# A DeltaNet and sparse-attention step on one core: the state recurrence of a head moved into the next head's stretch

## The chip, the cores and the metric

The kernel runs on one core of a Trainium2 chip. The metric is the device time of one execution in microseconds (us). The kernel before was timed three times: 3114.80, 3132.26 and 3139.53 us, so its median is 3132.26 us.

TensorE (PE) does the matmuls and, against an identity, the transposes. VectorE (DVE), ScalarE (ACT) and GpSimd (POOL) do elementwise work, and SyncE (SP) issues most of the DMAs. Each engine runs its own instructions strictly in the order in which they stand in the program. Engines meet only at semaphores: an instruction that waits holds up everything behind it on its own engine. PE writes into PSUM, which has 8 banks; the other engines read it from there.

## The reference, cut to what matters

One layer over 1024 prompt tokens and 128 sample tokens (8 streams of 16). Its input projection feeds two groups of 8 heads each. Group A is attention over selected keys. Group B is a gated DeltaNet; per head and per block of tokens it needs a triangular solve and then a recurrence over blocks:

```
m_mat = a_mat + eye                      # a_mat = strict lower (k*beta) k^T * decay
sol = triangular_solve(m_mat, [v*beta, k*beta*exp(gc)])
u, w = sol[..., :DV], sol[..., DV:]
def step(s, inp):                        # one block after another
    v_new = u_n - w_n @ s
    o = qg_n @ s + qk_n @ v_new
    s = s * exp(gl_n) + kd_n^T @ v_new
o_b = rmsnorm(o, gnorm_w) * silu(z_B)    # the output norm
```

For the prompt the state `s` starts at zero; for the samples it comes from an input. Both groups' outputs are concatenated and projected, and a residual and a final norm follow.

## The kernel before, in words

The kernel has six parts, one after the other: normalise the inputs, project them and select the keys, prepare tables, `run_heads`, attend the samples, and project out. The change touches only `run_heads` (lines 955 to 1709) and the order that it follows.

`run_heads` handles one head of each group at a time. The kernel works with 8 prompt tiles of 128 tokens and one tile of 128 sample tokens, all in float32. The work of a head is cut into named steps. A-steps are attention: `A_logits` (L1349), `A_bias` and `A_max` (DVE), `A_exp` (ACT), `A_turn_p` (transposes of the probabilities, L1365), `A_values` (L1374), `A_scale`, `A_turn_o`. D-steps are the DeltaNet: `D_keys` (POOL, L1157 to L1159: three products over a whole head), `D_turn` (L1393), `D_decay` and `D_gram` (L1403, L1409), `D_first`, 29 `D_level` steps that invert the triangular matrices by doubling (PE L1437, L1451, L1452; ACT copies WT; DVE updates TU, L1654; POOL masks Bm, L1168), `D_solve` (L1462), the sample steps, and per tile `D_read` (two matmuls with the state S, L1502 and L1505; then vn on DVE, L1679) and `D_state` (two matmuls with vn, L1510 and L1511; then S on DVE, L1685). N-steps turn and normalise the keys of the next head (`N_turn` L1330, `N_unit` L1609). P-steps are the output norm of the previous head: `P_norms` (DVE L1697, one multiplication of all of o, 128 x 1152) and `P_out` (L1526, L1704).

The order is one list of steps per head, made by `head_order` with `weave`, which spreads one list of steps evenly between the items of another. Every engine walks the same list and issues its own part of each step. So the list is the order of every engine at once. Before the change it is, per head: P of the previous head between the first D-steps; the grams with attention of tiles 0 to 2; the levels with attention of tile 3, and later with the N-steps and the sample steps; then solves, reads and states of this head, woven with attention of tiles 4 to 7.

SP issues the loads and stores in an order of its own (`head`), with waits. PSUM: banks 0 to 3 belong to the D-steps, 4 and 5 to the logits (5 also to `N_turn`), 6 to the transposed probabilities, 7 to values; the states write banks 0, 2 and 3.

Of the kernel before, what the change touches and what calls it, by code (L numbers as in the profile page):

```python
# [8 lines left out]
ACT = mybir.ActivationFunctionType  # L9
ALU = mybir.AluOpType  # L10
# [869 lines left out]
def weave(main, between):  # L880

    out, done = [], 0
    for i, step in enumerate(main):
        upto = (i + 1) * len(between) // len(main)
        out += [step] + between[done:upto]
        done = upto
    return out


def head_order(first, last):  # L890

    finish = [] if first else FINISH

    def score(t):
        return [("A_logits", t), ("A_bias", t), ("A_max", t), ("A_exp", t)]

    def attend(t, following):
        ahead = score(t + 1) if following else [None] * 4
        turn_o = ("A_turn_o", t - 1) if t not in (0, 4) else None
        turn_p2 = ("A_turn_p2", t) if t >= 4 else None
        steps = [ahead[0], ("A_turn_p", t), ahead[1], turn_p2, turn_o, ahead[2], ("A_values", t), ahead[3], ("A_scale", t)]
        return [step for step in steps if step]

    grams = [("D_decay", 0)]
    for t in range(1, TILES):
        grams += [("D_decay", t), ("D_gram", t - 1)]  # L910
    grams += [("D_gram", TILES - 1)]
    turns = [("D_gates", 0), ("D_keys", 0)] + [("D_turn", i) for i in range(5)]
    rows = [] if last else [("N_tails", 0)]
    early = attend(0, True) + attend(1, True) + attend(2, True)
    score0 = score(0)
    order = weave(turns, finish[:1] + score0)
    order += weave(grams[:7], finish[1:] + rows) + weave(grams[7:], early)
    order += [("D_first", g) for g in range(len(QUADS))]

    levels = [("D_level", s) for s in range(len(LEVEL_STEPS) + LAG)]  # L920
    split = len(levels) * 2 // 3
    fill = attend(3, False) + [("A_turn_o", 3)]
    turned = [] if last else [("N_turn", t) for t in range(TILES)] + NORMS[:2]
    levels = weave(levels[:split], fill) + weave(levels[split:], turned)

    s = LEVEL_STEPS.index((SAMPLE_LEVELS - 1, 4)) + LAG + 4
    for step, every in (("D_solve_sample", 0), ("D_sample_state", 2), ("D_sample_turn", 3), ("D_sample_new", 1), ("D_sample_out", 2)):
        s += every
        levels.insert(levels.index(("D_level", s)), (step, 0))
    order += levels  # L930

    rest = ([] if last else [("N_done", 0)]) + score(4)
    for t in range(4, NT):
        rest += attend(t, t + 1 < NT)
    rest += [("A_turn_o", NT - 1)]
    if not last:
        k = len(rest) * 3 // 4
        rest = weave(rest[:k], NORMS[2:]) + rest[k:]
    states = [("D_solve", 0)]
    for t in range(NT):  # L940
        states += [("D_read", t)] + ([("D_solve", t + 1)] if t + 1 < NT else []) + [("D_state", t), ("D_square", t - 1 if t else NT)]
    return order + weave(states, rest) + [("D_square", NT - 1)]


OUT_BANKS = (5, 7, 6)
# [9 lines left out]
def run_heads(nc, io, scratch, keep, ident, tails):  # L955

    with ExitStack() as ctx:
# [11 lines left out]
        qkT = sbt("qkT", [P, TILES, 2, P])  # L969
        ssq = sbt("ssq", [P, 3, TILES, 2])  # L970
        osq = sbt("osq", [P, 4, TILES])
        cur = sbt("cur", [P, GATES, TILES])
# [1220 lines left out]
```

## Time and profile before

| | |
|---|---|
| runs | 3114.80, 3132.26, 3139.53 us, median 3132.26 |
| the profiled execution | 3137.72 us, span 3136.0 us, mean granted clock 0.952 |
| PE busy | 2872.5 us, 92% of the span |
| DVE busy | 1442.0 us, 46% |
| ACT, POOL busy | 959.5 us, 851.1 us |
| `run_heads`, first POOL product to last store of mixB | 1798.56 to 2618.13 us |

The profile gives for an engine the time in which some instruction of it was in flight. Matmuls are pipelined: they follow each other faster than one of them lasts. A view by lines groups instructions of one source line; a view of windows gives the busy time of every engine in a stretch; a timeline shows instructions with the idle time before them in brackets, and what ended it. PE, DVE and ACT share nothing but the semaphores, so an idle time of PE matters wherever PE's order is the longest.

### The profile page before, as it was taken

What the parts mean: (1) busy time and instruction counts of PE and PEld (TensorE: products, weight loads), DVE (VectorE), ACT (ScalarE), POOL (GpSimd) and SP (SyncE); (2) the same over time, 40 slices, a digit from 0 to 9 for tenths busy, and PEclk for the clock granted to TensorE, in tenths of its full rate; (3) what the DMA queues carried; (4) which work ended last, traced back from release to release, by engine and by line L of the source; (5) the groups of instructions that cost most, each with busy time, mean ns of one, the idle gap of its engine ahead of it and who ended that gap; (6) DMA issues with size and microseconds to landing.
All of it is one profiled execution on the core that took longest, in us unless ns stands there. A gap on an engine that the chain in (4) does not pass through costs nothing. (4 is left out here: it accounts for less than half of the span.)

```text
span 3136.0 us, 43573 instructions
## 1 busy us (share of the span) xinstructions
PE 2872.5 (92%) x16275; PEld 2568.3 (82%) x16307; DVE 1442.0 (46%) x2735; ACT 959.5 (31%) x1922; POOL 851.1 (27%) x605
## 2 busy tenths in 40 slices
PE   4999999999999999999999498889888986799997
PEld 3899889889899898989999387678777874487876
DVE  7000010192286876757520166766676663325253
ACT  5111111232322322132211344554455433223221
POOL 6222112111112111111121233222322230255553
PEclk6999889999999998999999699999999996699999
DMA  3322212212122121212221411211122013446553
GB/s 124 76 76 75 66 55 63 63 53 66 56 62 63 55 73 43 75 49 82 60 64 57 168 33 44 74 51 53 44 73 74 15 44 87 163 149 231 172 184 127
DMA packets 249328, 254.37 MB, mean 81 GB/s; under 512 B 35896, under 2 KB 199264, under 8 KB 247888
## 3 DMA queue, kind: packets, MB, share of 16 engines
q1 hardware_dynamic: 237836, 208.43, 22.3%
q10 hardware_dynamic: 11360, 44.23, 3.5%
q8 instruction: 77, 1.26, 0.2%
q14 instruction: 55, 0.45, 0.0%
HBM read 190.11 MB, written 62.51 MB: 81 GB/s over the span
## 5 line engine op out<-in xcount | busy, mean ns | idle before, releaser
L492 PE MATMUL bank<-hH,wL 128*128 128x384 f32 (+1 forms) x2544 | 853.3, 335 | 15.0 <-POOL wL L338 15.0
L493 PE MATMUL bank<-hL,wH 128*128 128x384 f32 (+1 forms) x2544 | 851.8, 335 | 0.0
L494 PE MATMUL bank<-hH,wH 128*128 128x384 f32 (+1 forms) x2544 | 851.7, 335 | 0.0
L338 POOL TENSOR_TENSOR wL<-raw,wH 128x512 fp32r<-128x512 f32 (+1 forms) x244 | 316.3, 1296 | 1330.6 <-ACT wH L354 1330.6
L492 PEld LDWEIGHTS bank<-hH,wL 128*128 128x128 f32 (+1 forms) x2544 | 477.8, 188 | 19.3 <-POOL wL L338 15.3
L493 PEld LDWEIGHTS bank<-hL,wH 128*128 128x128 f32 (+1 forms) x2544 | 477.9, 188 | 0.9
L494 PEld LDWEIGHTS bank<-hH,wH 128*128 128x128 f32 (+1 forms) x2544 | 477.6, 188 | 0.8
L354 ACT ACTIVATE wH<-raw 128x512 fp32r<-128x512 f32 (+1 forms) x244 | 153.9, 631 | 912.4 <-PE bank L494 775.2
L2031 POOL TENSOR_TENSOR owL<-oraw,owH 128x2048 fp32r<-128x2048 f32 x48 | 224.1, 4670 | 258.6 <-ACT owH L2053 258.6
L2092 PE MATMUL ob<-owH,mL 128*128 128x512 f32 x576 | 226.7, 393 | 25.7 <-POOL owL L2031 25.7
L2093 PE MATMUL ob<-owL,mH 128*128 128x512 f32 x576 | 225.8, 392 | 0.0
L2094 PE MATMUL ob<-owH,mH 128*128 128x512 f32 x576 | 225.6, 392 | 0.0
L1168 POOL TENSOR_TENSOR Bm<-A,keep_level 128x512 f32<-128x512 f32 x168 | 171.2, 1047 | 168.4 <-DVE A L1630 89.8
L1654 DVE TENSOR_TENSOR TU<-TU,big 128x512 f32<-128x512 f32 (+1 forms) x216 | 133.5, 618 | 166.6 <-PE big L1452 166.6
L613 DVE TENSOR_SCALAR score<-relued,w_idx 128x512 f32<-128x512 f32 (+3 forms) x10 | 7.4, 739 | 383.1 <-ACT relued L422 382.7
L587 DVE MAX8 top<-score 128x8 f32<-128x1024 f32 (+6 forms) x200 | 175.3, 877 | 6.9
L588 DVE MATCH_REPLACE8 score<-top,score 128x1024 f32<-128x1024 f32 (+6 forms) x200 | 171.5, 858 | 0.0
L2053 ACT ACTIVATE owH<-oraw 128x2048 fp32r<-128x2048 f32 x48 | 91.8, 1913 | 231.5 <-PE ob L2094 220.3
L1452 PE MATMUL big<-WT,TU 128*128 128x128 f32 x816 | 152.8, 276 | 0.0
L2092 PEld LDWEIGHTS ob<-owH,mL 128*128 128x128 f32 x576 | 109.0, 189 | 51.7 <-issue 28.3
L1451 PE MATMUL big<-TU,WT 128*128 128x128 f32 x688 | 133.5, 276 | 0.0
L1437 PE MATMUL big<-TU,Bm 128*128 128x128 f32 x816 | 127.8, 279 | 5.9 <-POOL Bm L1168 5.9
(304 smaller groups left out, 4354.2 us busy)
## 6 DMA issues: line engine op xcount, KB each, us to landing
raw<-in_w_in SPq DMA_DIRECT2D x240, 256.0 KB, 2.8
oraw<-in_w_out SPq DMA_DIRECT2D x48, 1024.0 KB, 5.1
proj_scratch<-cbuf ACTq DMA_DIRECT2D x28, 576.0 KB, 2.8
proj_scratch<-region ACTq DMA_DIRECT2D x24, 576.0 KB, 3.1
y<-proj_scratch SPq DMA_DIRECT2D x24, 576.0 KB, 4.9
mraw<-mix_scratch SPq DMA_DIRECT2D x12, 768.0 KB, 5.5
x<-in_x_prompt SPq DMA_DIRECT2D x8, 1024.0 KB, 4.9
out_y_prompt<-yv ACTq DMA_DIRECT2D x16, 512.0 KB, 5.9
```

The source lines that it names most:

```text
L338: pool.tensor_tensor(wL[c % 2][:, :, 0:width], raw[c][:, :, 0:width], wH[c % 2][:, :, 0:width].bitcast(F32), ALU.subtract).then_inc(low_re ...
L354: nc.scalar.activation(wH[c % 2][:, :, 0:width], raw[c][:, :, 0:width], ACT.Copy).then_inc(high_ready, 1)
L492: pe.matmul(o, low, hH[:, kk, tok], start=first, stop=False)
L493: pe.matmul(o, high, hL[:, kk, tok], start=False, stop=False)
L494: last = pe.matmul(o, high, hH[:, kk, tok], start=False, stop=end)
L587: chain(V.max(top8[:, :], sc))
L588: chain(V.match_replace(out=sc, in_to_replace=top8[:, :], in_values=sc, imm_value=TAKEN))
L1168: pool.tensor_tensor(Bm[m % 2][:, lo:hi, :], A[:, lo:hi, :], K["level"][:, m, :].unsqueeze(1).to_broadcast([P, n, P]), ALU.mult).then_inc( ...
L2031: pool.tensor_tensor(wL[n % 2][:, :, :], raw[n % 2][:, :, :], wH[n % 2][:, :, :].bitcast(F32), ALU.subtract).then_inc(low_ready, 1)
L2092: pe.matmul(o, mL[:, kk, a], wH[n % 2][:, k, :], start=first, stop=False)
L2093: pe.matmul(o, mH[:, kk, a], wL[n % 2][:, k, :], start=False, stop=False)
L2094: last = pe.matmul(o, mH[:, kk, a], wH[n % 2][:, k, :], start=False, stop=end)
```

## The change

The list of steps of a segment is made by `segment_order(h)`. It gives each step a position between 0 and 84 and sorts by it; `spread` puts a list of steps evenly between two positions. There are 9 segments for 8 heads:

- The samples' steps, reads and states of a head are renamed E and run in the next segment, at positions 2 to 22 (samples) and 24 to 66 (reads and states), beside the grams and the levels of the next head. The output norm P of that head follows at 68 to 80. Segment 0 has no E and P, and a ninth segment has only E and P.
- The N-steps move from the levels' end to positions 10 to 33 (`N_turn`) and 38 to 58 (norms).
- Attention is spread over the whole segment. Logits of more than 512 keys are made in two pieces, both in bank 4.
- What one head's E needs while the next head's D runs is kept twice: `kd`, `qkd`, `egl`; `qkT` has three slots.
- PSUM: `N_tails`, `N_turn` and `A_turn_p` share bank 6, numbered through by one pair of semaphores, `six_turned` and `six_out`. Everything of E and P uses bank 5. `D_solve` alternates between banks 0 and 1.
- The first tile's read is left out, since the state is zero there, and S and o are copied from PSUM. The scaling of O1 by the gate moves from ACT to DVE. The gates are no longer copied into `cur`. `vmask` has a buffer of its own and is made in two halves.
- On SP, `load_qa` of the next head now stands behind `store_mixb` of the previous one.

```diff
-def head_order(first, last):
...
+def segment_order(h):
...
+    track = []
+    if h < H:
...
+        track += [(81, ("D_solve_sample", 0))]
+        track += spread([("D_keys", 0)] + [("D_turn", i) for i in range(5)], 0, 8)
+        track += spread(grams, 9, 27) + spread([("D_first", g) for g in range(len(QUADS))], 27.5, 30)
+        track += spread(levels, 31, 68) + spread([("D_solve", t) for t in range(NT)], 69, 84)
...
+        track += spread(score(0), 3, 9) + spread(attend(0) + attend(1) + attend(2), 10, 36)
+        track += spread(sum([attend(t) for t in range(3, NT)], []) + [("A_turn_o", NT - 1)], 37, 83)
+        if h + 1 < H:
+            track += [(10, ("N_tails", 0))] + spread([("N_turn", t) for t in range(TILES)], 12, 33)
+            track += spread(NORMS, 38, 58)
+    if h:
+        sample = [("E_sample_state", 0), ("E_sample_turn", 0), ("E_sample_new", 0), ("E_sample_out", 0), ("E_sample_back", 0), ("E_sample_back", 1)]
+        states = [("E_state", 0)]
+        for t in range(1, NT):
+            states += [("E_read", t), ("E_square", t - 2 if t > 1 else NT), ("E_state", t)]
+        states += [("E_square", NT - 2), ("E_square", NT - 1)]
+        track += spread(sample, 2, 22) + spread(states, 24, 66) + spread(FINISH, 68, 80)
+    return [step for _, step in sorted(track, key=lambda item: item[0])]
...
+                for h in range(H + 1):
+                    if h:
+                        load_zb(h - 1)
+                        store_samples(h - 1)
+                        if h < H:
+                            load_state(h)
...
+                    if h + 2 < H:
+                        load_y(h + 2)
+                    if h:
+                        store_mixb(h - 1)
+                    if h + 1 < H:
+                        load_qa(h + 1)
...
+                def logits(h, t, i=0):
+                    p = piece(t, i)
+                    if p == 0:
+                        wait(pe, qa_loaded, h, 16)
+                    wait(pe, lg_ready, h, p)
...
+                def read(h, t):
+
+                    wait(pe, s_ready, h, t)
+                    wait(pe, o_ready, h, t + 1)
+                    wait(pe, uw_ready, h, t + 1)
+                    pe.matmul(WS, uw[:, t, 1, :], S[:, :], start=True, stop=True)
+                    pe.matmul(O1, qkT[:, t, q_slot(h), :], S[:, :], start=True, stop=True).then_inc(ws_done.sem, 1)
+
+                def state(h, t):
+                    if t:
+                        wait(pe, vn_ready, h, t)
+                        wait(pe, o1_scaled, h, t)
+                        new = vn[:, :]
...
+                def read(h, t):
+                    wait(dve, ws_done, h, t)
+                    if t >= 2:
+                        wait(dve, oo_done, h, t)
+                    V.tensor_tensor(vn[:, :], uw[:, t, 0, :], WS, ALU.subtract).then_inc(vn_ready.sem, 1)
+                    V.tensor_scalar(o[:, t, :], O1, gate(h, G_EXP, t), None, ALU.mult).then_inc(o1_scaled.sem, 1)
```

The first place is PE's order where a tile's state is computed: tile 4 of a head before, tile 6 now. The names: S is the state, uw the solved u and w, TU and WT the matrices of the levels, lg the logits, keep_vN the values, vn the new v. Before:

```order
L1502 MATMUL big<-S,uw 128x128
L1505 MATMUL big<-S,qkT 128x128
L1374 MATMUL big<-keep_vN,PT 128x128 x6
L1462 MATMUL big<-vb,TU 128x128
L1463 MATMUL big<-TU,kbe 128x128
L1510 MATMUL big<-vn,kd 128x128
L1511 MATMUL big<-vn,qkd 128x128
```

Now:

```order
L1500 MATMUL big<-S,uw 128x128
L1501 MATMUL big<-S,qkT 128x128
L1431 MATMUL big<-TU,Bm 128x128 x2
L1445 MATMUL big<-TU,WT 128x128
L1446 MATMUL big<-WT,TU 128x128
L1445 MATMUL big<-TU,WT 128x128
L1446 MATMUL big<-WT,TU 128x128
L1371 MATMUL big<-keep_vN,PT 128x128 x5
```

The read of the previous head stands before a level step and values of this one, and another two level steps follow before the two matmuls with vn.

The second place is DVE's order around the output norm, L1697 before and L1686 now. Before, it stands at a head's start, ahead of the first logits and the decays:

```order
L1693 TENSOR_SCALAR osq<-osq 128x9
L1695 RECIPROCAL osq<-osq 128x9
L1697 TENSOR_TENSOR o<-o,osq 128x1152
L1559 TENSOR_TENSOR lg<-big,keep_alibi 128x128
L1564 TENSOR_REDUCE am<-lg 128x1
```

Now it stands behind the last level step and ahead of the bias of the last attention tile:

```order
L1640 TENSOR_TENSOR TU<-TU,big 128x2x128
L1682 TENSOR_SCALAR osq<-osq 128x9
L1684 RECIPROCAL osq<-osq 128x9
L1686 TENSOR_TENSOR o<-o,osq 128x1152
L1546 TENSOR_TENSOR lg<-big,keep_alibi 128x512
L1693 SCALAR_TENSOR_TENSOR mixB<-big,keep_gnw,zb 128x512
L1546 TENSOR_TENSOR lg<-big,keep_alibi 128x512
```

The norm left the stretch of the grams and now stands in front of the bias that the last tile's attention waits for.

The third place is SP's order, one head. Before:

```order
L1109 DMA mix_scratch<-mixB 128x1152
L1084 DMA zb<-proj_scratch 128x1152
L1088 DMA Ss<-in_state_delta 128x8x128
L1092 DMA out_new_conv_prompt<-tailN 9x1x128
L1093 DMA out_new_conv_sample<-tailN 72x1x128
L1097 DMA out_new_delta_sample<-Ss 128x8x128
L1072 DMA y<-proj_scratch 128x1152 x3
L1076 DMA qa<-proj_scratch 128x1024
L1101 DMA mix_scratch<-mixA 128x1024
```

Now:

```order
L1122 DMA out_new_delta_prompt<-S 128x128
L1088 DMA y<-proj_scratch 128x1152 x3
L1126 DMA mix_scratch<-mixB 128x1152
L1092 DMA qa<-proj_scratch 128x1024
L1118 DMA mix_scratch<-mixA 128x1024
L1096 DMA za<-proj_scratch 128x1024
```

The load of the next head's queries (qa) stands directly behind the store of mixB, which waits for the last output step of the segment.

## Rows read from the trace of the kernel before

**Rows 1.** Windows, whole heads 0, 2 and 7: busy us (instructions), clock, DMA share, GB/s.
```profile
core 0: us, PE busy (x) PEld busy (x) DVE busy (x) ACT busy (x) POOL busy (x), PEclk, DMA share, GB/s
1798.38:1901.60 103.22, 92.23 (x658) 80.96 (x663) 62.21 (x165) 50.30 (x133) 29.54 (x25) 0.96 0.14 48
2004.07:2106.50 102.43, 89.91 (x666) 78.44 (x669) 66.65 (x168) 50.27 (x134) 30.67 (x25) 1.00 0.17 57
2516.30:2618.50 102.20, 87.31 (x640) 76.15 (x642) 64.09 (x166) 41.86 (x121) 30.67 (x25) 0.98 0.12 40
```
**Rows 2.** Windows, four stretches of head 2: turns and grams, levels, their end, states.
```profile
2003.20:2030.00 26.80, 20.13 (x121) 15.57 (x123) 23.57 (x70) 12.69 (x41) 14.57 (x10) 1.00 0.34 108
2030.00:2066.00 36.00, 36.00 (x325) 36.00 (x324) 16.32 (x29) 13.46 (x37) 14.30 (x16) 1.00 0.01 2
2066.00:2074.00 8.00, 6.02 (x34) 4.29 (x34) 5.31 (x15) 4.05 (x7) 1.80 (x1) 1.00 0.22 65
2074.00:2105.60 31.60, 27.76 (x190) 22.58 (x190) 21.48 (x54) 20.01 (x53) 0.00 (x0) 1.00 0.21 74
```
**Rows 3.** Groups by line, PE, five heads (1903 to 2415 us): count, busy, mean ns, idle.
```profile
L1452 PE MATMUL big<-WT,TU 128*128 128x128 f32 x510 | 95.3, 275 | 0.0
...
L1374 PE MATMUL big<-keep_vN,PT 128*128 128x128 f32 x360 | 47.1, 276 | 5.9 <-DVE mixA L1585 5.9
```
**Rows 4.** Timeline, PE, head 2: start, us, line, count, idle before and its releaser.
```profile
2042.84 0.61 PE L1437 MATMUL big<-TU,Bm 128*128 128x128 f32 x4
2043.28 0.39 PE L1451 MATMUL big<-TU,WT 128*128 128x128 f32 x2
...
2071.55 0.49 PE L1462 MATMUL big<-vb,TU 128*128 128x128 f32 x2 [1.27 <-DVE TU L1654]
...
2099.26 0.49 PE L1510 MATMUL big<-vn,kd 128*128 128x128 f32 x2 [0.99 <-DVE vn L1679]
...
2101.39 0.63 PE L1365 MATMUL big<-ident,lg 128*128 128x128 f32 x4 [0.87 <-ACT PT L1206]
```
**Rows 5.** Timeline, DVE and POOL: the output norm and the keys' product, two places each.
```profile
2004.54 2.86 DVE L1697 TENSOR_TENSOR o<-o,osq 128x1152 f32<-128x1152 f32 x1 [0.28 <-ACT osq L1286]
2007.32 0.28 DVE L1559 TENSOR_TENSOR lg<-big,keep_alibi 128x128 f32<-128x128 f32 x1
...
2613.67 1.36 DVE L1697 TENSOR_TENSOR o<-o,osq 128x1152 f32<-128x1152 f32 x1 [0.28 <-ACT osq L1286]
...
1800.63 2.11 POOL L1158 TENSOR_TENSOR kd<-nat,cur 128x1152 f32<-128x1152 f32 x1
...
2006.14 3.23 POOL L1158 TENSOR_TENSOR kd<-nat,cur 128x1152 f32<-128x1152 f32 x1
```
**Rows 6.** Timeline, the last head's last tile and its output norm.
```profile
2609.05 0.29 DVE L1679 TENSOR_TENSOR vn<-uw,big 128x128 f32<-128x128 f32 x1 [1.74 <-PE big L1502]
2609.39 0.49 PE L1510 MATMUL big<-vn,kd 128*128 128x128 f32 x2
2609.92 0.35 DVE L1685 SCALAR_TENSOR_TENSOR S<-S,egl,big 128x128 f32<-128x128 f32 x1 [0.24 <-PE big L1510]
...
2611.29 1.28 ACT L1286 ACT_TABLE_LOAD   x1
...
2615.09 2.18 PE L1526 MATMUL big<-ident,o 128*128 128x128 f32 x9 [2.34 <-DVE o L1697]
```
**Rows 7.** The views of the tiles Ss and qa: first and last start; landing.
```profile
L1479 PE MATMUL big<-wq,Ss x128: 195/276/276, 1852.2 to 2568.9; 128*128 128x32 f32 x128
L1097 SPq DMA_DIRECT2D out_new_delta_sample<-Ss x8: 394/400/409, 1866.3 to 2580.4; - x8
DMA to landing us min/median/max: 3.2/3.5/5.8
```
**Rows 8.** Groups by line, 1760 to 2620 us: the unit scaling of the keys, and TU.
```profile
L1609 DVE TENSOR_TENSOR nat<-nat,ssq 128x1152 f32<-128x1152 f32 x16 | 21.6, 1353 | 0.3
L1654 DVE TENSOR_TENSOR TU<-TU,big 128x512 f32<-128x512 f32 (+1 forms) x216 | 133.5, 618 | 166.6 <-PE big L1452 166.6
```

More of the change, by code:

```diff
@@ L877, in _ @@
                 dve.wait_ge(acted, 6)
[L880 to L887, printed above, removed]
-def head_order(first, last):
[L896 to L942, printed above, removed]
@@ L1042, in wait_before, with wait_two_before, piece, width @@
             eng.wait_ge(sig.sem, sig.before(h, k))
-        def part(t, q):
-            return PARTS.index((t, q)) + 1
+        def wait_two_before(eng, sig, h, k):
+            if h >= 2:
+                eng.wait_ge(sig.sem, sig.now(h - 2, k))
+        def piece(t, i):
+            return PIECES.index((t, 512 * i))
+        def width(t, i):
+            return min(512, (t + 1) * P - 512 * i)
+        def gate(h, g, t=None):
+            return K["gates"][:, h, g, :] if t is None else K["gates"][:, h, g, t:t + 1]
+        def q_slot(h):
+            return 2 * (h % 2)
         def quad(b):
             return big[:, b, :].rearrange("p (t c) -> p t c", t=4)
+        WS, O1, DS, O2 = (big[:, 5, i * P:(i + 1) * P] for i in range(4))
+        turn = {}
+        def number(order, h):
+            for name, k in order:
+                if name in ("N_tails", "N_turn", "A_turn_p", "A_turn_p2"):
+                    turn[name, h + int(name[0] == "N"), k] = len(turn) + 1
+        number(PREPARE, -1)
+        for h in range(H):
+            number(segment_order(h), h)
+        def last_turn(h, t):
+            return turn["A_turn_p" if t < 4 else "A_turn_p2", h, t]
         def run(order, steps, h):
@@ L1365, in turn_p @@
                         last = pe.transpose(quad(6)[:, kb - q, :], lg[t % 2][:, kb * P:(kb + 1) * P], ident[:, :])
[L1366 to L1376 removed]
+                    last.then_inc(six_turned, 1)
@@ L1378, in turn_o, with values @@
+                def values(h, t):
+                    pe.wait_ge(six_out, last_turn(h, t))
+                    wait(pe, mixa_ready, h, t)
+                    for kb in range(t + 1):
+                        last = pe.matmul(big[:, 7, 0:P], PT[t % 2][:, kb, :], K["vN"][:, kb, h // GROUP, :], start=(kb == 0), stop=(kb == t))
+                    last.then_inc(pv_done.sem, 1)
                 def turn_o(h, t):
@@ L1527, in out @@
                     last.then_inc(o_turned.sem, 1)
-                def steps(kv):
-                    return {
-                        "N_tails": turn_tails, "N_turn": natural, "A_logits": logits_of(kv), "A_turn_p": turn_p, "A_turn_p2": lambda h, t: turn_p(h, t, 4),
-                        "A_values": values_of(kv), "A_turn_o": turn_o, "D_turn": qk_turn, "D_decay": decay, "D_first": first,
-                        "D_level": level, "D_solve": solve, "D_sample_state": sample_state, "D_sample_turn": sample_turn,
-                        "D_sample_out": sample_out, "D_read": read, "D_state": state, "P_out": out, "D_solve_sample": solve_sample, "N_done": prepared}
@@ L1537, in _ @@
-                run(PREPARE, steps(0), -1)
-                for h in range(H):
-                    run(head_order(h == 0, h == H - 1), steps(h // GROUP), h)
-                run(FINISH, steps(1), H)
+                over_heads({
+                    "N_tails": turn_tails, "N_turn": natural, "A_logits": logits, "A_logits2": lambda h, t: logits(h, t, 1), "A_turn_p": turn_p, "A_turn_p2": lambda h, t: turn_p(h, t, 4),
+                    "A_values": values, "A_turn_o": turn_o, "D_turn": qk_turn, "D_decay": decay, "D_gram": gram, "D_first": first,
+                    "D_level": level, "D_solve": solve, "D_solve_sample": solve_sample, "E_sample_state": sample_state, "E_sample_turn": sample_turn,
+                    "E_sample_out": sample_out, "E_sample_back": sample_back, "E_read": read, "E_state": state, "P_out": out})
```

420 lines of the change are left out of this document (199 added, 221 removed).

## The prediction, made before the changed kernel ran

> **What bounds the kernel now.** I read the windows of whole heads first. A head takes 102.4 us, with PE busy 89.9, DVE 66.7, ACT 50.3 and POOL 30.7 at full clock [rows 1], so PE's order sets the time and no other engine is near. From the first product at 1798.6 to the last store of mixB at 2618.1 `run_heads` takes 819.6 us, eight heads.
>
> Busy is not work, since matmuls overlap. In a dense stretch four of L1437 start at 2042.84 and the next line at 2043.28, so one record of 128 columns is issued every 0.1115 us, while one is in flight for 0.275 [rows 3, 4]. I counted a head's records in units of 128 columns, from the lines view and the code: levels 290 (L1452 alone 510/5 = 102 [rows 3]), values 72, logits 72 and their masks 18, grams 36, probabilities 36, states and solves 96, samples 40, other transposes 74, decays 18. Together 752, or **83.9 us** of issue. A head loses 102.4 - 83.9 = **18.5 us**.
>
> Where? The four stretches of head 2 tell [rows 2]. In the levels PE is busy 36.0 of 36.0 and DVE only 16.3: nothing is lost. In the turns and grams PE has 20.1 of 26.8 and DVE 23.6: DVE sets the pace there. The levels' end and the states lose the rest, in waits for TU (1.27), vn (0.99), PT (0.87) [rows 4]. So three quarters of a head have slack on one engine and the levels have it on the other; spreading work over both can only win what lies in these 18.5 us.
>
> **The change, part by part.**
>
> *Work.* The first tile's read goes: 4 records, 83.9 becomes 83.4 us. The mask pieces cost PE nothing new. DVE gets the O1 scaling (7 times about 0.26 where it follows directly) and four more bias pieces, and loses a read, a memset and the copy of the gates: about 2 us more, spread over the segment. ACT loses as much. None of it is on PE's path outside the places below.
>
> *Grams.* The norm of o leaves this stretch with its two small operations and three `P_out` products, about 5 us of DVE; sample steps, a first state and one read come in, about 4 us. By adding up DVE's items in order at the pitch of the timeline I get 16 us from the first bias to the last gram and 4.4 us more to the end of `D_first`, starting about 3.3 us in, behind the sample matmuls. With 2 us of its own waits DVE ends at 25.7; PE has 23.8 us of work until it needs that. Loss 2 to 4 us, I take 3, against 9.5 before (26.8 less 17.3 of issue in the same count).
>
> *Levels with the E chain.* 15 hand-overs (7 reads, 8 states) now stand among the level steps, with N's sums and unit scalings. DVE's items come to about 26 us beside 39 us of PE. A read has about 2.5 us of PE work behind it before its state step, and vn and O1 need 0.42 + 0.6. Bounds: nothing, as the levels lose now, and 1.27 us for each hand-over, the longest wait that PE has for DVE [rows 4], 19 us in all. I take 1.5 us, near the low end, because a level step waits only for the TU of two steps earlier, 2.7 us of PE work.
>
> *Output norm at position 68.* It sits before the bias of tile 7. PE has `A_turn_p` and one `D_solve` to do, 0.9 us, then it needs that bias. DVE first does the last TU (0.35), two small operations and the wait for ACT's root (0.8), the product, the bias (0.68). The product was 2.86 us in the middle heads, while POOL's kd took 3.23 instead of 2.11; at the very end, with POOL idle, it took 1.36 [rows 5]. POOL has nothing at position 68, so I take 1.36: 3.4 - 0.9 = 2.5 us lost. With 2.86 it would be 4.0. The Trainium skill's page "SBUF — State Buffer", section "Who interferes with whom", says that a DVE instruction with two SBUF inputs and a GpSimd instruction that reads SBUF shut each other out for a whole instruction. The trace agrees (2.86 against 1.36), and it also speaks against the change: see the fourth rival.
>
> *The end of a segment.* The last tile's bias, maximum, exp, two transposes each waiting for ACT's copy out of the one bank 6, values, and the output steps between them: step by step I find PE waiting 1.1 us for mixA, 0.85 for the copy between `A_turn_p` and `A_turn_p2` (0.87 in the trace [rows 4]) and twice about 0.3. That is 2.5 us. At the start of the next segment `D_turn` waits for the last copy of uw, 0.6. The queries: SP issues mixB's store behind the last `P_out`, then qa. That landed in 3.5 us, 5.8 at most [rows 7]; PE has 5.9 us of work until it needs qa. So nothing is lost, or 1 us at worst.
>
> *Sum of a middle segment.* 83.4 + 3 + 1.5 + 2.5 + 2.5 + 0.6 = 93.5; I add 1 us for waits that I have not found: **94.5 us**. Between 89 (half of all this) and 99.
>
> *Segment 0* lacks E and P: 105 records less, 71.7 us of issue. Waits 6 us, and 3 for its start at the lower clock, as head 0 also took longer than its neighbours while it had no norm to do [rows 1]: 81. *Segment 7* lacks N, 30 records: 80.1 + 8.5 = 88.5.
>
> *Segment 8* is new, and nothing covers it. Samples: from the last head's sample matmul at 2568.9 to the store at 2580.4 there are 11.5 us [rows 7]; at the shortest I add up 9; I take 10. First state 1.3. Then seven tiles in a chain: WS to vn 0.42, vn and O1 0.55, two matmuls with vn 0.7 until DVE starts, S and o 0.65, and semaphores: 2.5 us each, against 0.87 from vn to S in rows 6 for its half. 17.5 us. The norm: ACT's table load 1.28, root, product 1.36, transposes and products with PE and DVE taking turns, 7.6 us. Sum 36.4. PE is hardly busy there, and at the end of `run_heads` its nine transposes took 2.18 us, twice 0.11 each: the lower of its two clock levels, 1.2 instead of 2.4 GHz, where the engine had just waited 2.3 us [rows 6]. I add 2.6 us: **39 us**.
>
> *Total.* 81 + 6 x 94.5 + 88.5 + 39 = 775.5, against 819.6: 44 us less. The profiled execution took 3137.72 us (span 3136.0), so it would be 3093.6. It lies 5.5 us above the median of 3132.26; I apply the difference to the median: **3088 us**.
>
> **The rivals.**
>
> 1. *Denser than I count* (15%). The waits overlap each other, and segments take 88 to 90 us. For it: the levels already run without a loss. 78 + 6 x 89 + 84 + 38 = 734, 86 us less: 3047.
>
> 2. *Most of it comes back elsewhere* (20%). DVE's long items fall between TU updates, ACT's table loads (1.28 us each [rows 6]) delay WT copies, and segments take 98 to 100 us. 84 + 6 x 99 + 93 + 42 = 813, 7 us less: 3125, no change.
>
> 3. *The chain stalls the levels: slower* (10%). Place: the E hand-overs within the level steps. DVE is in order. At a read it waits for PE's WS, and the TU updates of this head stand behind it; PE then waits for TU. That costs the level stretch, which loses nothing now. Price: the wait for vn in the trace, 0.99 us [rows 4], at 15 hand-overs, in seven segments: 104 us. 3088 + 104 = 3192. It decides from 0.7 us per hand-over, where the total gets 1% above before. Against it: two level steps of slack, and DVE's share of 26 in 39 us.
>
> 4. *DVE and POOL shut each other out in the levels* (8%). The unit scalings of the keys (L1609, 1.353 us each [rows 8]) ran beside an idle POOL in the states stretch [rows 2] and now stand at 50 to 58, where POOL masks Bm. At the ratio of rows 5 each takes 1.5 us more, two per segment, seven segments: 21 us if PE waits for all of it, 3109. The page named above would have it so. TU's slack speaks against PE seeing it. The rule also gives back POOL's 1.1 us in kd and DVE's 1.5 at the norm, which my sum has.
>
> **How the numbers follow.** My forecast, segments of 92 to 97 us, has 47%; the rivals 15, 20, 10 and 8. 1% is 31 us and about what a measurement of this kernel can tell from no change. Faster by more than 1% needs middle segments below 96.4: nearly all of my case, rival 1 and a little of rival 4: 0.60. Within 1%: rival 2, most of rival 4, the edge of mine, and a part of rival 3: 0.29. Slower by over 1%: the rest of rival 3 and what I have not seen: 0.11. The range leaves out rival 3 and the far side of rival 1: **3048 to 3130**.
>
> **What would show it.** In the profile after, windows from one `D_keys` to the next should be 92 to 97 us with PE busy 87 to 90 and DVE near 67. The output norm should take 1.36 us in every segment but stand before an idle PE of about 2.5 us at the second piece of the last logits. kd should take 2.11. The last segment should show PE idle for most of 39 us at a low granted clock. Middle segments over 99 us, with PE waiting for TU inside the levels, would make the prediction wrong, as would a wait for qa above 2 us at the first logits.

## The result, and the profile of the changed kernel

The changed kernel takes **3181.82 us** (median of four runs, 3179.67 to 3183.72). The kernel before took 3123.74 us beside it. The ratio is 1.0155, 95% interval [1.0131, 1.0180]: **slower by 1.6%**. The forecast was 3088 us.

The totals of the kernel before lie between 3111 and 3142 us over all the comparisons, more than one change of order is worth. In the profiled executions `run_heads` begins between 1776.0 and 1798.6 us, though nothing ahead of it was edited. So I read each version by the length of `run_heads` in its one profile, from the first product of `kbe` on POOL to the last store of mixB. Before, that is 819.6 us; after, 2663.48 - 1791.46 = **872.0 us**, 52.4 more. The prediction had 775.5. This measure has a spread of its own: e4 below edits only the last segment, and its middle segments took 104.1 to 107.9 us at granted clocks of 1.00 to 0.95, where the changed kernel's took 104.1 to 105.8. Their means differ by 0.5 us. Segments at the same granted clock agree far more closely, and I compare those where I can.

The windows of the kernel after, with the same columns as [rows 1]: segment 0, the first and the fifth of the six middle segments, segment 7, segment 8.

```profile
1791.46:1883.57 92.11, 79.23 (x566) 69.77 (x571) 54.67 (x130) 41.30 (x104) 28.06 (x25) 0.96 0.10 36
1883.57:1987.67 104.10, 87.65 (x659) 77.26 (x664) 66.75 (x176) 46.38 (x127) 30.29 (x27) 1.00 0.17 55
2304.97:2410.76 105.79, 89.34 (x659) 78.36 (x664) 66.75 (x176) 46.45 (x127) 30.28 (x27) 0.98 0.17 55
2516.53:2615.00 98.47, 83.37 (x626) 73.62 (x632) 59.84 (x167) 37.37 (x112) 29.62 (x26) 1.00 0.11 35
2615.00:2661.00 46.00, 26.95 (x95) 18.84 (x95) 13.76 (x45) 6.35 (x24) 2.08 (x2) 0.53 0.12 37
```

In the fifth PE and DVE are as busy as before (89.9 and 66.7 in [rows 1]), and the segment is 3.3 us longer. The first did the same work at a granted clock of 1.00 and is 1.7 us shorter than the five at 0.98. PE issues 0.1115 x 748 = 83.4 us of work, so a segment of 105.8 us loses 22.4 us where a head of before lost 18.5. The idle times in brackets in PE's timeline add up to 15.8 us in this segment (17 waits) and to 11.8 in head 2 of before (21). A wait costs more than its bracket: I estimate 0.16 us more, the 0.275 us that a record is in flight less the 0.1115 after which the next could have been issued. By this count 18.6 of the 22.4 us are waits, 1.7 are the clock, and 2.1 I can't place. The view of waits for PE, 1900 to 2500 us, names them: waiting line, what ended the wait, us in total, times, the longest.

```profile
PE big L1356 <- DVE lg L1546: 30.4, 18, 2.2
PE big L1364 <- ACT lg L1311: 10.7, 5, 2.1
PE big L1347 <- ACT PT L1226: 8.9, 11, 0.8
PE big L1347 <- ACT nat L1226: 7.7, 5, 1.5
PE big L1500 <- DVE S L1672: 7.0, 12, 0.6
PE big L1371 <- DVE mixA L1576: 5.9, 5, 1.2
```

L1356 is the mask of a piece of the logits, L1546 the bias on DVE that empties bank 4, L1364 the transposes of the probabilities, L1347 `N_turn`. Four of these six rows are waits for a PSUM bank that another engine has not emptied yet (L1356: bank 4, L1347: bank 6, L1371: bank 7). In the kernel before, the same view has no single wait over 1.3 us. TU, which had 1.27 of it in [rows 4], is in no row of this view any more.

The largest row in place. The timeline of head 5's segment, PE and DVE, three second pieces:

```profile
2359.92 0.68 DVE L1546 TENSOR_TENSOR lg<-big,keep_alibi 128x512 f32<-128x512 f32 x1
2360.66 0.28 PE L1356 MATMUL big<-keep_mask,keep_identb 128*128 128x256 bf16 x1 [1.39 <-DVE lg L1546]
...
2376.99 0.68 DVE L1640 TENSOR_TENSOR TU<-TU,big 128x512 f32<-128x512 f32 x1
2377.58 0.68 DVE L1546 TENSOR_TENSOR lg<-big,keep_alibi 128x512 f32<-128x512 f32 x1
2378.32 0.34 PE L1356 MATMUL big<-keep_mask,keep_identb 128*128 128x384 bf16 x1 [1.48 <-DVE lg L1546]
...
2390.56 1.36 DVE L1686 TENSOR_TENSOR o<-o,osq 128x1152 f32<-128x1152 f32 x1 [0.27 <-ACT osq L1306]
2391.84 0.68 DVE L1546 TENSOR_TENSOR lg<-big,keep_alibi 128x512 f32<-128x512 f32 x1
2392.58 0.44 PE L1356 MATMUL big<-keep_mask,keep_identb 128*128 128x512 bf16 x1 [2.20 <-DVE lg L1546]
```

Each wait ends as DVE's bias of the *first* piece ends, and in the code PE waits there for exactly that (`lg_ready`). The second piece follows the first within a few PE instructions and both use bank 4. At 2377.58 the bias stands behind a TU update, at 2391.84 behind the output norm. The third wait, 2.20 us, is the one that the prediction had as the norm's term; the first two it had nowhere. Behind the third wait the granted clock falls for some microseconds (windows, same columns):

```profile
2392.00:2395.00 3.00, 2.42 (x6) 1.35 (x7) 0.52 (x1) 0.00 (x0) 0.00 (x0) 0.63 0.00 0
2395.00:2398.00 3.00, 2.26 (x15) 2.02 (x14) 1.25 (x2) 1.26 (x3) 0.00 (x0) 0.80 0.00 0
2398.00:2401.00 3.00, 2.56 (x23) 2.59 (x24) 2.25 (x6) 0.28 (x1) 0.00 (x0) 1.00 0.02 5
```

The wait for `nat` is in the grams (timeline, ACT, DVE and PE):

```profile
2316.55 0.34 DVE L1604 SCALAR_TENSOR_TENSOR decays<-big,keep_gates,keep_dmN 128x128 f32<-128x128 f32 x1
...
2316.93 0.42 ACT L1260 ACTIVATE decays<-decays 128x256 f32<-128x256 f32 x1 [1.56 <-DVE decays L1604]
2317.25 0.15 ACT L1264 ACTIVATE egl<-big 128x1 f32<-128x1 f32 x1
2317.30 0.48 ACT L1226 ACTIVATE nat<-big 128x384 f32<-128x384 f32 x1
...
2317.84 0.55 PE L1347 MATMUL big<-ident,y 128*128 128x128 f32 x3 [1.54 <-ACT nat L1226]
```

ACT idles 1.56 us for DVE's differences while the copy that PE needs stands behind the Exp. The copy itself takes 0.48.

The last segment, PE's timeline of one tile, and its output norm, which answers to [rows 6]:

```profile
2630.66 0.77 PE L1512 MATMUL big<-vn,kd 128*128 128x128 f32 x2 [0.73 <-DVE o L1663]
2631.21 0.63 PE L1513 MATMUL big<-vn,qkd 128*128 128x128 f32 x2
2632.53 0.77 PE L1500 MATMUL big<-S,uw 128*128 128x128 f32 x2 [0.69 <-DVE S L1672]
2633.09 0.63 PE L1501 MATMUL big<-S,qkT 128*128 128x128 f32 x2
2634.46 0.77 PE L1512 MATMUL big<-vn,kd 128*128 128x128 f32 x2 [0.73 <-DVE o L1663]
...
2655.72 1.28 ACT L1306 ACT_TABLE_LOAD   x1
...
2658.68 1.11 PE L1522 MATMUL big<-ident,o 128*128 128x128 f32 x4 [3.99 <-DVE o L1686]
```

A tile takes 2634.46 - 2630.66 = 3.80 us, and the two matmuls of a step stand 0.55 us apart at a granted clock of 0.53, the lower level.

### The profile page after: what moved, and what is told of

Its sections match the earlier page's. It is cut to its first block and busy times, and to the rows that moved or that the text cites. A ratio compares the mean times of both kernels' runs of the same rounds, so it can differ in the third digit from the quotient of the medians.

```text
span 3177.9 us, 43677 instructions
## 1 busy us (share of the span) xinstructions
PE 2868.3 (90%) x16235; PEld 2567.0 (81%) x16275; DVE 1444.9 (45%) x2799; ACT 928.7 (29%) x1858; POOL 848.5 (27%) x613
## 5 line engine op out<-in xcount | busy, mean ns | idle before, releaser
L1226 ACT ACTIVATE WT<-big 128x256 f32<-128x256 f32 (+1 forms) x216 | 78.3, 369 | 222.5 <-PE big L1431 221.8
```

## The experiments

Lengths of `run_heads` and means of the six middle segments, both in us and each from the one profiled execution. A starred total is a single run.

| | total, us | ratio to before | run_heads | middle |
|---|---|---|---|---|
| before | 3123.7 to 3136.1 | 1 | 819.6 | 102.5 |
| after | 3181.8 | 1.0155 [1.0131, 1.0180] | 872.0 | 105.5 |
| e1 order of before | 3179.8 | 1.017 [1.013, 1.021] | 869.7 | 109.0 |
| e2 second piece later | 3134.6* | | 823.2 | 99.1 |
| e3 turns in the levels | 3194.6* | | 899.7 | 109.4 |
| e4 filler at the end | 3174.2* | | 864.0 | 106.0 |
| e5 = e2 + e4 | 3109.1 | 0.9949 [0.9914, 0.9984] | 809.3 | 98.7 |
| e6 = e2 + last head in its own segment | 3094.9 | 0.9899 [0.9866, 0.9933] | 797.2 | 99.2 |
| e7 = e2 + attention ends earlier | 3140.0* | | 830.5 | 100.1 |
| e8 = e2 + ACT's copies first | 3100.6* | | 807.5 | 96.7 |
| e9 = after + ACT's copies first | 3173.6* | | 861.7 | 103.9 |
| e10 = e2 + e6 + e8 | 3089.1 | 0.9876 [0.9840, 0.9911] | 777.5 | 96.3 |
| e11 = e10 + norm earlier | 3077.2 | 0.9839 [0.9795, 0.9883] | 767.1 | 94.1 |
| e12 = e1 + second piece later | 3186.9* | | 871.7 | 109.7 |

**e1: the change's banks and pieces in the order of before.** `segment_order` makes the woven list of before, with E in its own head's segment:

```diff
-        track += spread(sample, 2, 22) + spread(states, 24, 66) + spread(FINISH, 68, 80)
+    return order + weave(states, rest) + [("E_square", NT - 2), ("E_square", NT - 1)]
```

> The changed kernel's resources (shared bank 6, logits in pieces in bank 4, E and P in bank 5, O1 scaled on DVE) with the order of before: the states of a head in its own segment, no ninth segment. Two theories. Resources: the middle segments are long because transposes share bank 6 and the two pieces of the logits share bank 4; then this kernel is slower per head than before's 102.4 us, by the waits for the second piece (four per head, 1 to 2 us each) and is about 107 us per head, 3160 us in all. Order: the resources cost little and the new order costs; then this kernel has 102 to 103.5 us per head and is within 10 us of before.

A head takes 109.0 us, 6.5 more than before and 2 more than the first theory had, in almost the same order. So what the change does besides the order (one bank for pieces, one for all turns, one for E, and the work moved between engines, which e1 keeps too) costs 6.5 us per head, and the new order wins 3.5 of them back. At a granted clock of 1.00 the three are 102.5 before, 107.6 in e1 and 104.1 after: 5.1 lost, 3.5 won. All that the new order wins, and a little more, goes into the ninth segment: 872.0 against 869.7.

**e2: the second piece after the turn of the output.**

```diff
-("A_bias", a), ("A_logits2", a2), ("A_turn_p2", turn_p2), ("A_bias2", a2), ("A_turn_o", turn_o),
+("A_bias", a), ("A_turn_p2", turn_p2), ("A_turn_o", turn_o), ("A_logits2", a2), ("A_bias2", a2),
```

> The changed kernel with the second piece of the logits moved behind the second turn of P and the turn of o. If PE's waits for DVE's bias in front of the second piece (1.39, 1.48 and 2.20 us in a middle segment) are a matter of one bank for both pieces, two of the three waits go and a middle segment takes 102.5 to 103.5 us instead of 105.8. If they only stand for DVE being late altogether (its order, the norm), the wait moves to the next step that needs DVE or ACT, and the segment stays within 1 us of 105.8. The wait behind the norm, 2.2 us, should stay in part in both.

48.9 us less in `run_heads` by moving two names in a list. L1356 is gone from the rows of waits, even behind the output norm: there PE still has a turn of the output and a solve to do. This is more than either theory had: 99.1 us for a middle segment where 102.5 to 103.5 was the better case. The wait for mixA (1.2 us) went as well, and the norm's wait did not stay in part, as expected. At a granted clock of 1.00 a segment falls from 104.10 to 97.40 us.

Two middle segments of e2 take 97.4 us and four 99.9 to 100.3. The waits in two neighbours add up to the same (10.0 us each in brackets). Windows of two neighbours, two stretches of the longer one, and one at the same place in a shorter one:

```profile
1982.32:2079.72 97.40, 86.88 (x659) 77.26 (x664) 67.07 (x176) 46.62 (x127) 30.32 (x27) 1.00 0.18 59
2079.72:2179.67 99.95, 89.56 (x659) 79.78 (x664) 67.06 (x176) 46.71 (x127) 30.32 (x26) 0.97 0.18 58
...
2170.00:2173.00 3.00, 2.16 (x11) 1.95 (x12) 0.00 (x0) 1.25 (x4) 0.00 (x0) 0.62 0.00 0
2173.00:2176.00 3.00, 2.68 (x13) 2.31 (x12) 0.62 (x3) 1.19 (x5) 0.00 (x0) 0.50 0.39 147
2272.00:2275.00 3.00, 2.57 (x23) 2.37 (x23) 0.62 (x3) 1.51 (x5) 0.00 (x0) 1.00 0.39 151
```

The 2.5 us are the granted clock, which fell behind the wait for the last exp (2.1 us) in some heads and not in others.

**e3: the turns of the next head moved from the grams into the levels.**

```diff
-("N_turn", t) for t in range(TILES)], 12, 33) ... spread(NORMS, 38, 58)
+("N_turn", t) for t in range(TILES)], 33, 52) ... spread(NORMS, 54, 66)
```

> The changed kernel with N_turn moved from positions 12 to 33 to positions 33 to 52, among the level steps, and the norms of the keys to 54 to 66. If the waits in the first third (for PT, nat and tails, 4.7 us of issue per middle segment) come from turns standing close to each other on the one bank 6 where ACT also has the decays, they go, and a middle segment takes 101.5 to 103 us. If ACT and DVE are simply the pace of that stretch, PE waits for them at other steps: 104.5 to 106 us.

Neither: the waits for bank 6 in the first third went, but segments grew by about 4 us. The waits came up at new places (PE, 1900 to 2500 us):

```profile
PE big L1356 <- DVE lg L1546: 37.1, 17, 2.6
PE big L1364 <- ACT nat L1226: 12.1, 18, 0.7
...
PE big L1512 <- DVE Ss L1656: 8.5, 5, 1.7
```

Bank 6 is now contested by N and the attention in the levels, and E runs ahead of DVE's sample states in the grams. Moving a step to where its engine is free does not help when what it waits for is a shared bank.

**e4: products nobody reads, in the last segment only**, behind E's matmuls, in bank 0, with one wait in front of them for the last solve, which uses that bank:

```diff
+    if h == H - 1:
+        for _ in range(n):
+            pe.matmul(big[:, 0, 0:P], ident[:, :], ident[:, :], start=True, stop=True)
```

> The changed kernel with two matmuls of the identity into the unused bank 0 behind every E step of PE in the last segment alone (four behind the sample's products), more work and no less. If the last segment is long because PE runs there at the lower clock level (a tile of the chain takes 3.81 us where I had counted 2.5), PE stays at the higher level and a tile takes 2.5 to 2.9 us, the segment about 38 to 42 us instead of 48. If the clock is not what makes it long, a tile takes 3.8 us or more.

Windows, and PE's timeline of a tile at the same place as above:

```profile
2625.00:2650.00 25.00, 18.33 (x130) 15.43 (x128) 10.14 (x37) 4.71 (x18) 0.00 (x0) 1.00 0.08 24
2650.00:2660.00 10.00, 2.71 (x9) 1.62 (x9) 2.73 (x4) 0.00 (x0) 0.06 (x1) 0.54 0.15 61
...
2630.93 0.46 PE L1511 MATMUL big<-S,uw 128*128 128x128 f32 x2 [0.24 <-DVE S L1685]
2631.23 0.39 PE L1512 MATMUL big<-S,qkT 128*128 128x128 f32 x2
...
2633.72 0.46 PE L1511 MATMUL big<-S,uw 128*128 128x128 f32 x2 [0.24 <-DVE S L1685]
```

A tile takes 2.79 us instead of 3.80. From the store of head 6's mixB to that of head 7 it is 42.1 us instead of 51.8. The lower level costs this chain 1.0 us per tile. In the norm at the end, where no products were added, the granted clock is still 0.54.

**e5: e2 and e4 together.**

> The changed kernel with both repairs: the second piece of the long logits after the turn of the output (the order of e2_second_piece_later) and the filler matmuls of the last head's states and norm (e4_filler_last_segment). If the two losses are separate, as I think, they add up: middle segments 97.4 and 99.95 as in e2, the last segment about 42 instead of 51.8 us from its first store to its end, the total 3134.6 - 9.7 = 3125, ratio to before 0.996 to 1.000. Rival: part of what e2 won was only a shift of the waits, and the last segment's clock does not carry over to this order; then 3132 to 3137, and a last segment near 50 us.

The two add up. `run_heads` is 13.8 us shorter than in e2: 12.0 from the start of segment 7 on (130.1 instead of 142.2 us) and 1.8 ahead of it, where three middle segments instead of two are of the short kind. The total, 3109.1, lies below the expected 3125; `run_heads` began at 1777.5 here and at 1796.2 in e2.

**e6: e2, and head 7's states behind its own solves in segment 7.** A copy of the E steps (F) for head 7; the ninth segment holds only the output norm:

```diff
+    if h == H - 1:
+        track += chain("E", 2, 18, 20, 46) + spread(FINISH, 48, 57) + chain("F", 59, 69, 71, 92)
```

> e2's order, but segment 7 takes the states of head 6 early (positions 2 to 46, its norm 48 to 57) and then those of head 7 itself behind its solves (59 to 92) beside the end of the attention; nothing but the output norm is left after it. My theory: about 48 us of the last segment are the price of stretching the states over a following segment, because behind the last head there is none to cover them. Segment 7 then has 752 - 30 + 96 + 40 = 858 records, 95.7 us of issue, and 15 to 20 us of waits; with 8 us of norm the time from the start of segment 7 (2477.2 in e2) to the last store is 119 to 124 us instead of 142; total 3112 to 3117, ratio to before 0.993 to 0.997. Rival: DVE sets the pace where two heads' states stand in one segment (66.7 us of its own and 25 more within 110), the tiles of head 7 wait behind TU updates and attention; then 135 to 145 us and no gain, 3128 to 3140.

From the start of segment 7 to the last store 116.4 us, against 142.2 in e2: 25.8 us for a new list of positions (and SP's last stores in the order to match). The rival is out, and it is more than expected: 119 to 124 us, and a total of 3112 to 3117 where 3094.9 was measured.

**e7: e2, with attention ending at 79 instead of 83.**

> e2's order with the attention's steps for tiles 3 to 7 spread over positions 37 to 79 instead of 37 to 83, so that solves stand behind the last exp. Theory: PE waits 2.3 us per segment for the last tile's exp because nothing else is left for it, and the solves cover that: middle segments 95.5 to 96.5 at full clock instead of 97.4, 98 instead of 99.95, total 3120 to 3127. Rival: ACT carries the exp and the copies of the solves in order, so what PE gains at the exp it loses at the solves' copies and at the next head's first turn, which waits for the last of them: 97 to 98.5, total 3132 to 3140.

The wait for the last exp fell from 2.1 to 0.5 us, as in the theory, and the segments grew to 100.1 us, above both ranges, by another way than the rival said. PE, 1900 to 2500 us:

```profile
PE big L1371 <- DVE mixA L1576: 13.7, 12, 1.3
...
PE big L1356 <- DMA qa<-proj_scratch: 7.6, 6, 2.4
```

With the output norm's place unchanged, the store of mixB, behind which SP issues the load of the next queries, stands 1.8 us ahead of the next segment in each of these heads. In the changed kernel it stands 4.0 us ahead, in e2 4.0 to 5.6.

**e8: e2, and on ACT alone the copies out of bank 6 ahead of a decay's Exp.**

```diff
+                for i in range(1, len(order)):
+                    if order[i][0] in ("N_turn", "A_turn_p") and order[i - 1][0] == "D_decay":
+                        order[i - 1:i + 1] = [order[i], order[i - 1]]
```

> e2's order on every engine but ACT; on ACT each copy of bank 6 (the natural rows and the probabilities) that stood directly behind the Exp of a decay goes ahead of it. Theory: in the grams PE waits for bank 6 not because the copy is long (0.48 us) but because it stands in ACT's order behind an Exp that waits 1.56 us for DVE's differences. Then the 4.7 us per segment of waits on bank 6 fall by 2 to 3.5 us, middle segments 94 to 95.5 at full clock instead of 97.4, total 3112 to 3122. Rival: DVE paces this stretch (23.6 of 26.8 us before), the wait for bank 6 only moves to the grams, which then wait for a later Exp: 97 to 98, 3131 to 3137.

The wait of 1.5 us for `nat` is gone from the view; bank 6's waits in the first third fell from 4.7 to 1.7 us per segment (3.9 to 1.2 in brackets). Middle segments are 96.7, 2.4 less. No segment of e8 ran at a granted clock of 1.00; in e10, with the same order in its middle segments, two did and took 94.9 us, inside the expected 94 to 95.5. The theory holds. **e9** makes the same edit in the changed kernel itself:

> The changed kernel with only ACT's order altered, as in e8_act_copies_first; the second piece stays where the change put it. If the waits on bank 6 in the grams and those at the second piece are separate losses, this wins what e8 won over e2 in a segment, 1.2 to 2.4 us: middle segments 103.3 to 104.6 instead of 105.77, total 3162 to 3172 from 3179.7. Rival: what e2 removed made room for e8's gain, and here the grams' time comes back at the logits; then 105.5 to 106 and no change in the total.

10.3 us less in `run_heads`. The mean segment falls by 1.6 us, not 2.4, but the clock hides the rest: at a granted clock of 1.00 it is 104.10 to 101.60 here and 97.40 to 94.89 from e2 to e10, 2.5 us both times. The losses are separate. **e10** puts e2, e6 and e8 together:

> The three edits together: second piece later (e2), ACT's copies first (e8), last head's states in its own segment (e6). From e6: six middle segments shorter by what e8 won over e2 (96.2 to 97.6 us instead of 97.4 to 100) and segment 0 by 1.7 us, 13 to 17 us in all, 3094.9 becomes 3078 to 3083, ratio to before 0.983 to 0.987. Rival: the last segment, which holds two heads' states, does not gain and ACT's order delays its copies; then 3085 to 3092.

`run_heads` takes 777.5 us, 19.7 less than in e6, a little more than expected. The median of six runs, 3089.1, lies above the expected range and in the rival's, but `run_heads` began at 1792.3 us here and at 1776.0 in e6. Of the rival's condition this much is so: segment 7 and what follows hardly gained (115.5 against 116.4 us).

**e11: e10, states at 24 to 60 and the norm at 61 to 73.** In the changed kernel ACT stood like this ahead of the last exp (timeline):

```profile
2400.72 0.38 ACT L1226 ACTIVATE uw<-big 128x256 f32<-128x256 f32 x1 [3.15 <-PE big L1458]
...
2401.12 1.28 ACT L1311 ACT_TABLE_LOAD   x1
...
2402.42 1.15 ACT L1311 ACTIVATE lg<-lg,am 128x1024 f32<-128x1024 f32 x1
...
2403.71 0.66 PE L1364 MATMUL big<-ident,lg 128*128 128x128 f32 x4 [2.14 <-ACT lg L1311]
```

ACT idled for 3.15 us and then loaded the table, because the load stands in its queue behind a copy of a solve that PE had not made.

> e10 with the states of the middle segments at 24 to 60 instead of 24 to 66 and the output norm at 61 to 73 instead of 68 to 80, so that ACT's root and its two table loads come before the exp of tile 6 and not between those of 6 and 7. Theory: 1.28 us of the 2.31 us that PE waits for the last exp is the table load behind the root: middle segments 1.0 to 1.5 us shorter, 6 to 9 us in the total, 3070 to 3075. Rival: the exp of tile 7 is late because ACT, in order, first copies the solves that PE hands it; the table load is hidden beside that, and the norm now stands in the levels, where DVE is busier: middle segments 0 to 2 us longer, 3080 to 3095.

The wait for the last exp falls from 2.14 to 1.15 us, and middle segments from 96.3 to 94.1. At the same granted clock it is 1.4 us, as the theory had it (94.9 to 93.4 at 1.00, 96.2 to 94.8 at 0.98); the rest of the 2.1 is that fewer segments see the clock fall. Segment 0 is 2.6 us longer, and the total, 3077.2, lies between the two expected ranges. Two of them, windows:

```profile
2070.19:2163.63 93.44, 86.72 (x664) 77.20 (x664) 66.66 (x176) 46.13 (x127) 30.77 (x27) 1.00 0.19 62
2163.63:2258.40 94.77, 88.08 (x664) 78.73 (x664) 66.63 (x176) 46.24 (x127) 30.75 (x26) 0.98 0.19 61
```

This version is faster than both kernels: ratio to before 0.9839 [0.9795, 0.9883].

**e12: e1, with e2's edit.**

> The kernel of e1_old_order (the change's banks and pieces, the order of before, states in their own head's segment) with the second piece of the long logits moved behind the turn of the output, as in e2. In e1 three second pieces wait 0.5, 1.4 and 1.4 us per head (3.3 us of its loss of 26.5). Theory: the piece's place costs in either order, and moving it gives back 3 to 4 us per head, 105 to 106.5 us instead of 109.2, 848 us from the first key product to the last store instead of 869.7; the stretch's own gain is then what is left against e2's 97.4 to 100, 6 to 8 us per segment, less its uncovered last segment. Rival: in the old order, where PE waits for DVE in the states anyway, the waits go to mixA and S, and a head stays at 108 to 109.

The rival holds. In the order of before the edit wins nothing (871.7 against 869.7; at a granted clock of 1.00 a head takes 107.5 against 107.6): PE waits for the exps instead, 24.6 us over 600 where e1 had 12.0, up to 2.8 at once:

```profile
PE big L1382 <- ACT lg L1329: 24.6, 16, 2.8
```

My reading is that the bias, the maximum and the exp of a tile hang on the piece, and that there they were already last; no run tests it. With this edit in both, the stretched order is 10.6 us per segment ahead of the order of before (99.1 against 109.7).

## Why the prediction was wrong

In `run_heads` it is 96.5 us out: 11.1 in segment 0, 66.0 in the six middle segments, 19.4 in the last two (10.0 and 9.5).

The terms of a middle segment against head 5's segment of 105.8 us, in us, with 0.16 us added to each wait as above:

| term | forecast | measured |
|---|---|---|
| second pieces, without the one behind the norm | 0 | 3.2 |
| grams (waits for bank 6) | 3 | 4.7 |
| levels with the E chain | 1.5 | 2.4 |
| output norm (the third second piece) | 2.5 | 2.4 |
| the end of the segment | 2.5 | 5.2 |
| first turn | 0.6 | 0.7 |
| not found: the clock 1.7, the rest 2.1 | 1 | 3.8 |
| sum | 11.1 | 22.4 |

**Work: right.** PE busy 89.3, DVE 66.7, as forecast.

**"The mask pieces cost PE nothing new", and in DVE's part "four more bias pieces": the step that failed.** I priced the pieces as work. They are hand-overs. The kernel before wrote up to 1024 columns into two banks and DVE emptied both with one add. The change writes piece 1 into bank 4, waits until DVE has emptied it, and writes piece 2 into the same bank. The Trainium skill's page "PSUM — Partial Sum Buffer", section "PSUM bank collisions raise a hardware error", asks for semaphores by bank (or by a quadrant of one), not by address. No run here tried other columns of bank 4 for the second piece, and none gave it a bank of its own in the new order, so what is shown is the price of two uses of one bank in this place of the order, not that of the bank alone. In the profile it is 30.4 us over 600: three waits a segment, of which the forecast had only the last. Undoing the adjacency gave back 6.4 us per middle segment, where the forecast was missed by 11.0 (105.5 against 94.5); but about 2.4 of the 6.4 are the norm's term, which the forecast had, and some is the wait for mixA, so the pieces alone explain 3.2 of the miss, and the clock that fell behind the third of them up to 1.7 more.

**Grams, 3 us: too little.** I summed DVE's items and looked at PE's waits for DVE. The loss came through ACT: bank 6 is emptied by an engine that stands, in order, behind DVE's differences. Sharing bank 6 between N and attention was in the text of the change, and I gave it no price. Changing ACT's order alone gave 2.5 us of it back (e8 and e9).

**Levels with the E chain, 1.5 us: nearly right.** S and the sample states cost about 2.4 us per segment, and TU hardly stalls. Rival 3, the only slower one, named a mechanism that did not happen; the time it gave, 3192, was near for the wrong reason.

**Output norm, 2.5 us: right in size (2.20), wrong in what follows it.** It stood before the second piece, as forecast. What I left out is that in five of six middle segments the granted clock fell for a few microseconds behind this wait. The product took 1.36 us in every segment, as forecast, and the keys' product 2.11. Rival 4 asked for slower unit scalings beside POOL in the levels; they took 1355 ns on average, against 1353 in [rows 8]. The overlap was there all the same: in seven segments of the changed kernel POOL started a product for Bm 0.55 to 0.73 us into the first unit scaling. In head 5's segment that product took 1.94 us where the next one of the same shape took 1.28, while DVE's scaling took 1.36. DVE, which had begun first, lost nothing; POOL was held up, whose products PE did not wait for in the levels. That agrees with the rule that I cited from the page "SBUF — State Buffer" of the Trainium skill; what failed in rival 4 is which engine it let wait.

**Segment end, 2.5 us: too little.** PE lost 1.3 us on mixA, 0.9 on PT, near the forecast, and 2.3 on the last exp, which my step by step list had not: I had counted ACT's table load and root under the norm and not in the queue ahead of the exp. The load takes 1.28 us here. The Trainium skill's page "ScalarE: Activation LUTs", section "What ACT_TABLE_LOAD costs", gives 1283 ns for it, with which the trace agrees, and about 1380 ns more for a drain. In the timeline under e11 ACT's copy ends at 2401.10, the load stands at 2401.12 and the exp at 2402.42, so there is no such drain here; the measurement decides.

**Segment 8, 39 us: 48.5.** The latency chain was 2.5 us per tile in the sum; it is 2.79 at full clock and 3.80 at the lower level. Seven tiles at 1.3 us more each are 9.1. I added 2.6 us for the clock in all; it cost at least 9.7 (e4, where it stayed low in the norm). The prediction also took the ninth segment as given, and e6 shows that most of it need not exist.

**Segment 0, 81 us: 92.1.** Moving the second piece took it to 86.3 (e2), ACT's order to 84.2 (e8). The last 3 us I did not trace.

The edits of e2, e8 and e11 together bring a middle segment to 94.1 us, beside the forecast of 94.5. That shows what the losses were, not that the sum was nearly right: e11 also moved the norm and the states, which the forecast took as given.

**The queries: right.** No wait for qa in the changed kernel, and up to 2.4 us of it as soon as the attention ends 4 positions earlier (e7).

One thing stays open: segments of e1 take 6.5 us more than before, and only 3.3 us of that are second pieces (0.34 and twice 1.24 in brackets), which moving did not win back (e12). Its largest group of waits is another: for DVE to empty the values' bank into mixA, 23.1 us over 600 where before had 7.0. Whether that comes from a shared bank or from the O1 scaling that DVE took over was not tried.

## What to carry to other kernels

Price a shared buffer by its turn-round and not by its work: writer, reader's place in its own in-order queue, reader's duration, writer again. Two uses of one bank that stand next to each other in the writer's order cost the whole turn-round; with as much other work between them they cost nothing in the stretched order (e2). Where the reader's result is what everything waits for anyway, moving them apart wins nothing (e12). Where one engine sets the end and its busy time doesn't change, look for who empties what it fills, and what stands ahead of that in the emptying engine's queue. When work is moved one stage later, the last stage has nothing to hide it; give the last iteration the old order.

## What was not expected of the hardware

- A latency chain between PE and DVE, whose matmuls are 4 of 128 columns per tile, takes 3.80 us per tile at a granted clock of 0.53 and 2.79 at 1.00, though PE is busy only 18.3 of 25 us even with the added products. Products that nobody reads paid for themselves: 9.7 us of 51.8.
- One wait of about 2.2 us between dense stretches was followed by a granted clock below 1.00 for 3 us windows in a row (0.63, then 0.80; in e2, 0.62, then 0.50). In the changed kernel the same wait had no fall behind it in the first of the six middle segments. In e2 the wait for the last exp was followed by a fall in four of six middle segments, about 2.5 us each, and not in the other two.
- Executions of unedited code ahead of `run_heads` differ by up to 23 us (1776.0 to 1798.6). Totals of single runs could not have ranked these orders. The lengths inside one profile did, and most sharply where segments of the same granted clock were compared: e4's middle segments, the code of the changed kernel, spread by 3.7 us with the clock.
